# Columns of the first half ahead of the second half's sums, the mixer's four output units held, banks shifted, step projection split

**Profile.** One profiled execution on the slowest core, in us unless ns is written; L12 is line 12 of the kernel. 1 busy time (PEld: TensorE's weight loads), 2 busy tenths in 40 slices (PEclk: granted clock), 3 DMA queues, 4 the chain that ended last, 5 costly groups with the idle time before them and its releaser, 6 DMA issues.

```text
span 2142.7 us, 29966 instructions
## 1 busy us (share of the span) xinstructions
PE 1960.5 (91%) x12346; PEld 1557.1 (73%) x12346; DVE 1150.8 (54%) x1583; ACT 883.4 (41%) x1288; POOL 47.4 (2%) x99
## 2 busy tenths in 40 slices
PE   7988776776679999998999999999999999999998
PEld 7973221221158887998999888888878989998887
DVE  5751100110037656467865676476674769656763
ACT  5521000000035444467744554354444667435552
POOL 0010000000000000000000100000000000001000
PEclk9988777777889999999999999999999999999999
DMA  7477999999984554533445455455545434455552
GB/s 278 185 267 324 421 420 421 421 421 421 421 362 159 217 195 164 190 138 119 148 158 179 178 196 183 171 177 196 186 171 194 158 104 146 153 179 182 195 188 87
DMA packets 66900, 486.05 MB, mean 227 GB/s; under 512 B 7424, under 2 KB 7424, under 8 KB 8544
## 3 DMA queue, kind: packets, MB, share of 16 engines
q1 hardware_dynamic: 65632, 476.25, 58.5%
q0 software_dynamic: 1152, 8.16, 1.0%
HBM read 483.33 MB, written 1.05 MB: 226 GB/s over the span
## 4 chain that ended last, share of the span: by engine, by line
PE 73%; DMA 10%; SPq 7%; DVE 4%; ACT 4%; issue 2%; POOL 1%; DVEq 0%; ACTq 0%; POOLq 0%
PE bank L1540 19%; PE bank L1555 12%; PE bank L1640 11%; DMA work<-in_w_experts 10%; PE bank L1873 8%; PE bank L1553 7%; SPq L1440 6%; PE bank L1569 3%; PE bank L1551 2%; PE bank L1368 2%; PE bank L1398 1%; PE bank L1421 1%; PE bank L1091 1%; ACT work L2248 1%; ACT work L2317 1%
## 5 line engine op out<-in xcount | busy, mean ns | idle before, releaser
L1518 DVE TENSOR_TENSOR ring_parts<-ring,work_parts 128x2048 fp32r<-128x2048 f32 x188 | 430.1, 2290 | 238.1 <-ACT work_parts L1511 222.9
L1511 ACT ACTIVATE work_parts<-ring 128x2048 fp32r<-128x2048 f32 x168 | 320.8, 1912 | 217.4 <-PE bank L1640 80.0
L1540 PE MATMUL bank<-work_parts 128*128 128x256 f32 x1376 | 319.5, 285 | 1.2 <-DVE ring_parts L1518 1.2
L1540 PE MATMUL bank<-rows_parts,work_parts 128*128 128x256 f32 x864 | 248.1, 287 | 2.9 <-ACT work L2253 2.9
L1540 PE MATMUL bank<-rows_parts,ring_parts 128*128 128x256 f32 x864 | 246.2, 285 | 0.0
L1540 PEld LDWEIGHTS bank<-work_parts 128*128 128x128 f32 x1376 | 240.9, 193 | 1.7 <-issue 1.5
L1555 PE MATMUL bank<-work_parts 128*128 128x512 f32 x840 | 213.2, 393 | 0.0
L1553 PEld LDWEIGHTS bank<-work_parts,ring_parts 128*128 128x128 f32 x1280 | 174.6, 190 | 12.3
L1398 PE MATMUL bank<-work 128*32 128x512 f32 x640 | 124.9, 877 | 62.2 <-DMA work<-in_w_experts 62.2
L1553 PE MATMUL bank<-work_parts,ring_parts 128*128 128x256 f32 x1280 | 178.5, 282 | 0.0
L1540 PEld LDWEIGHTS bank<-rows_parts,work_parts 128*128 128x128 f32 x864 | 168.0, 194 | 7.0 <-ACT work L2253 3.7
(11 more groups left out here) (387 smaller groups left out, 3162.5 us busy)
## 6 DMA issues: line engine op xcount, KB each, us to landing
ring<-in_w_layers SPq DMA_DIRECT2D x242, 1024.0 KB, 4.9
work<-in_w_experts SPq DMA_DIRECT2D x136, 1024.0 KB, 26.9
ring<-in_w_experts SPq DMA_DIRECT2D x48, 1024.0 KB, 26.7
ring<-in_w_first SPq DMA_DIRECT2D x16, 1024.0 KB, 5.0
columns<-in_w_experts SPq DMA_DIRECT2D x8, 1024.0 KB, 26.6
work<-in_post POOLq DMA_DIRECT2D x3, 1024.0 KB, 4.8
work<-in_second POOLq DMA_DIRECT2D x1, 2944.0 KB, 11.6
work<-in_first SPq DMA_DIRECT2D x1, 1805.5 KB, 11.4
```

Of the source, the lines that this page charges most:

```text
L1511: act.activation(his[j % len(his)], m.ring[U.slot(names[j])], ACT.Copy).then_inc(F["unit_hi"], 1)
L1518: dve.tensor_tensor(m.ring_r[slot], m.ring[slot], his[j % len(his)].bitcast(F32), ALU.subtract).then_inc(F["unit_lo"], 1)
L1540: mm = pe.matmul(out, w, x, start=k + n == 0, stop=k == KT - 1 and n == 2)
```

**Starting point.**

| | us |
|---|---|
| median of three runs | 2141.86 (2141.74 to 2142.43) |
| profiled execution | 2144.49 |
| its span | 2142.7 |
| TensorE, mean granted clock | 0.941 |
| joins of the second block: last product ends | 813.97, 1188.09, 1380.29, 1572.37, 1944.56 |
| the second block starts | about 623 |

**Reference program.**

```python
for l in range(2):
    x = x + 0.5 * rmsnorm(swiglu(rmsnorm(x, ffn1_pre_g[l]), w_ffn1_in[l], w_ffn1_out[l]), ffn1_post_g[l])
    h = rmsnorm(x, mix_pre_g[l])
    (z, xbc, dt_raw, rq, rk, rv, rg, aq, ak, av, gate) = split(h @ w_in[l])
    ys = [ssd_mixer(z, xbc, dt_raw, ...), retention_mixer(rq, rk, rv, rg, ...), attention(aq, ak, av, ...)]
    gates = sigmoid(gate + b_gate[l])
    y = sum(gates[m] * (ys[m] @ w_branch[l][m]) for m in range(3)) @ w_out[l]
    x = x + rmsnorm(y, mix_post_g[l])
    x = x + 0.5 * rmsnorm(swiglu(rmsnorm(x, ffn2_pre_g[l]), w_ffn2_in[l], w_ffn2_out[l]), ffn2_post_g[l])
```

**Patch.**

- In `bridge_vector`, scaled(0) moves ahead of the sum of bank (0,1), and next_columns(0) ahead of the sum of bank (1,1). This holds for all joins of the second block but the one out of the experts.
- In `ffn_tensor` the transposes of half 1 move from ahead of unit 1 to between its two column groups, so that its first eight float32 products on half 0 come ahead of them.
- The mixer's last product goes through `out_rows`: all four banks claimed, all four units held; t = 0 first, in the order unit 0 and 2, then 1 and 3, then t = 1. The order of the sums follows. The high parts get homes for 20 units, given by `END_HOME`, and `END_READ` says what must be read before a home is written. VectorE's splits move two places ahead in the third branch, and the first unit of f2 is split behind the bridge and not ahead of it.
- Seven places of the deal of banks are skipped in f1, which makes 232.
- The step projection runs as split products on parts of its weights; `m.hT` is no longer written in the mixer, and the low part of its columns comes straight from the bank in two operations of 128x128.

Context lines and the counters are left out; changed lines are whole.

```diff
@@ -85,6 +85,8 @@
     for i, name in enumerate(jobs):
+        if name is None:
+            continue
         b = i % banks
@@ -134,7 +136,15 @@
 
-LAYER_JOBS = ([f"f1.n.{i}" for i in range(4)] + ffn_in_jobs("f1")
+SKIPPED = range(4, 18, 2)
+
+
+def with_skips(jobs):
+
+    return [n for job in jobs for n in ([None, job] if job in [f"f1.in.{i}.a" for i in SKIPPED] else [job])]
+
+
+LAYER_JOBS = ([f"f1.n.{i}" for i in range(4)] + with_skips(ffn_in_jobs("f1"))
               + [f"f1.out.{n}.{t}" for n in range(2) for t in range(2)]
@@ -165,6 +176,9 @@
              + [f"mx.out.{n}.{i}" for n in range(2) for i in range(2)])
+
+END_HOME = [(6, 4, 5)[j % 3] for j in range(14)] + [None, 3, 5, 6, 4, None]
+END_READ = [None] * 3 + END_SPLIT[:11] + ["b.0.2", "g.2.3", "g.2.3", "b.2.0", "b.2.1", "b.2.2"]
@@ -1556,12 +1570,14 @@
 
-def whole_half(pe, B, U, ps, m, job, unit, t, ready=None):
+def whole_half(pe, B, U, ps, m, job, unit, t, ready=None, between=None):
 
 
     pe.wait_ge(*U.landed(unit))
     w = m.ring[U.slot(unit)].rearrange("p (k n) -> p k n", k=KT)
     for c in range(2):
+        if between and c == 1:
+            between()
         out = ps[B.bank(job)][:, c * T + t * P:c * T + (t + 1) * P]
@@ -1622,9 +1638,8 @@
                [F.at(("whole", "whole_act")[i % 2], FFN_BEFORE[f] + i // 2 + 1) for i in range(4)])
-    turn_half(pe, B, ps, m, F, f, 1)
     B.claim(pe, jobs[1])
-    whole_half(pe, B, U, ps, m, jobs[1], units[1], 0)
+    whole_half(pe, B, U, ps, m, jobs[1], units[1], 0, None, lambda: turn_half(pe, B, ps, m, F, f, 1))
     whole_half(pe, B, U, ps, m, jobs[0], units[0], 1, [B.drained(f"{f}.n.{i}") for i in range(4)])
@@ -1721,18 +1736,17 @@
 
-OUT_ORDER = {"f1": ((0, 0), (1, 0), (0, 1), (1, 1)), "mx": ((0, 0), (0, 1), (1, 0), (1, 1)),
-             "f2": ((0, 0), (1, 0), (0, 1), (1, 1))}
+OUT_ORDER = ((0, 0), (1, 0), (0, 1), (1, 1))
 
 
 def squared(F, f, n, t):
 
-    return F.at(f"{f}.pss", OUT_ORDER[f].index((n, t)) + 1)
+    return F.at(f"{f}.pss", OUT_ORDER.index((n, t)) + 1)
 
 
 def bridge_scalar(act, m, ps, B, F, f, next_columns):
 
-    for n, t in OUT_ORDER[f]:
+    for n, t in OUT_ORDER:
         job = f"{f}.out.{n}.{t}"
@@ -1804,11 +1818,13 @@
 
-    for n, t in OUT_ORDER[f]:
+    for n, t in OUT_ORDER:
         job = f"{f}.out.{n}.{t}"
         c = slice(n * 512, (n + 1) * 512)
-        if (n, t) == (1, 1):
+        if (n, t) == (0, 1):
             scaled(0)
+        elif (n, t) == (1, 1) and next_columns:
+            next_columns(0)
         dve.wait_ge(*squared(F, f, n, t))
@@ -1818,8 +1834,6 @@
                                      op0=ALU.mult, op1=ALU.add).then_inc(F[f"{f}.x"], 1)
-    if next_columns:
-        next_columns(0)
     scaled(1)
@@ -1903,9 +1917,24 @@
 
+    def out_rows(held, ready):
+
+
+        for t in range(TT):
+            for n in range(2):
+                B.claim(pe, f"mx.out.{n}.{t}")
+        parts = {}
+        for u in range(2):
+            for n in range(2):
+                parts[n, u] = unit_parts(pe, m, U, F, "end", END_SPLIT, 16 + 2 * n + u, m.ehi_r, KT // 2)
+                part_rows(f"mx.out.{n}.0", parts[n, u], u, 0, held, ready if n == 0 else None)
+        for n in range(2):
+            part_rows(f"mx.out.{n}.1", parts[n, 0], 0, 1, held).then_inc(U.parts_sem, 1)
+            part_rows(f"mx.out.{n}.1", parts[n, 1], 1, 1, held)
+
     turn_half(pe, B, ps, m, F, "mx", 0)
     split_rows_by_half(["rq.0", "rq.1"], "mx", MIX_SPLIT, 0, m.mhi_r, moving,
-                       [[F.at("mx.cols", 4 * t + i + 1) for i in range(4)] for t in range(TT)],
+                       [[F.at("mx.cols", i + 1) for i in range(4)], [B.drained(f"mx.n.{i}") for i in range(4)]],
                        lambda: turn_half(pe, B, ps, m, F, "mx", 1))
@@ -1927,9 +1956,11 @@
     B.claim(pe, "dt")
-    wdt = m.lp["wdt"].rearrange("p (k n) -> p k n", k=KT)
+    pe.wait_ge(*F.at("wdt_lo"))
+    wdt = [w.rearrange("p (k n) -> p k n", k=KT) for w in m.wdt_r]
     for k in range(KT):
-        mm = pe.matmul(ps[B.bank("dt")][0:16, 0:T], wdt[:, k, :], m.hT[:, k, :], start=k == 0, stop=k == KT - 1)
+        for n, (w, x) in enumerate(passes_of([w[:, k, :] for w in wdt], [x[:, k] for x in moving])):
+            mm = pe.matmul(split(ps[B.bank("dt")][0:16, 0:T], TT), w, x, start=k + n == 0, stop=k == KT - 1 and n == 2)
     mm.then_inc(B.full("dt"), 1)
@@ -2118,10 +2149,7 @@
     branch(2)
-    summed = (m.yhi_r[0], m.sumlo_r)
-    split_rows(["mx.out.0.0", "mx.out.0.1"], "end", END_SPLIT, 16, m.ehi_r, summed,
-               [F.at("sum_lo", i + 1) for i in range(4)])
-    split_rows_by_half(["mx.out.1.0", "mx.out.1.1"], "end", END_SPLIT, 18, m.ehi_r, summed, (None, None), lambda: None)
+    out_rows((m.yhi_r[0], m.sumlo_r), [F.at("sum_lo", i + 1) for i in range(4)])
@@ -2158,6 +2186,7 @@
     mix_columns_scalar(act, m, ps, B, F, 1)
+    act.activation(m.wdt_r[0], lp["wdt"], ACT.Copy).then_inc(F["wdt_hi"], 1)
     for j in range(2, 6):
@@ -2334,8 +2363,12 @@
 
-        if j < len(END_SPLIT):
-            unit_hi(act, m, U, F, END_SPLIT, j, m.ehi_r)
+        if j >= len(END_SPLIT):
+            return
+        if END_READ[j]:
+            act.wait_ge(*B.filled(END_READ[j]))
+        act.wait_ge(*U.landed(END_SPLIT[j]))
+        act.activation(m.ehi_r[j], m.ring[U.slot(END_SPLIT[j])], ACT.Copy).then_inc(F["unit_hi"], 1)
@@ -2362,9 +2395,9 @@
         end_unit(j)
+    bridge_scalar(act, m, ps, B, F, "mx", next_columns)
     for j in range(NEXT_UNITS["mx"]):
         next_unit(j)
-    bridge_scalar(act, m, ps, B, F, "mx", next_columns)
@@ -2397,16 +2430,14 @@
     for i in range(4):
-        job, c, tokens = f"mx.n.{i}", slice(2 * i, 2 * i + 2), slice(t * P, (t + 1) * P)
+        job = f"mx.n.{i}"
         dve.wait_ge(*F.at("mx.hi", 4 * t + i + 1))
-        whole = dve.tensor_tensor(m.hT[:, c, tokens], half_of(ps, B, job, t), bc(m.lp["gmix"][:, c], [P, 2, P]), ALU.mult)
-        if t == 0:
-            step(whole)
-        else:
-            whole.then_inc(B.free(job), 1)
-            dve.wait_ge(*B.drained(job))
-        dve.tensor_tensor(m.mhlo_r[:, t, c, :], m.hT[:, c, tokens], m.mh_r[:, t, c, :].bitcast(F32),
-                          ALU.subtract).then_inc(F["mx.cols"], 1)
+        bank = half_of(ps, B, job, t)
+        for k in range(2):
+            kk = 2 * i + k
+            ins = dve.scalar_tensor_tensor(out=m.mhlo_r[:, t, kk, :], in0=bank[:, k, :], scalar=m.lp["gmix"][:, kk:kk + 1],
+                                           in1=m.mh_r[:, t, kk, :].bitcast(F32), op0=ALU.mult, op1=ALU.subtract)
+        ins.then_inc(F["mx.cols"] if t == 0 else B.free(job), 1)
@@ -2419,6 +2450,8 @@
     step(dve.tensor_scalar(m.hbg, lp["bgate"], 0.5, None, ALU.mult))
+    dve.wait_ge(*F.at("wdt_hi"))
+    dve.tensor_tensor(m.wdt_r[1], lp["wdt"], m.wdt_r[0].bitcast(F32), ALU.subtract).then_inc(F["wdt_lo"], 1)
     dve.memset(m.xpad[:, :, 0:3], 0.0).then_inc(F["pad"], 1)
@@ -2668,8 +2701,11 @@
                 low(1 + i, m.ylo_r[i], (m.yret, m.yatt)[i], m.yhi_r[i])
+        if b == 2:
+            end_unit(u + 4)
+            end_unit(u + 5)
         for i in range(4):
-            end_unit(u + 4 + i)
+            end_unit(u + (4 if b == 1 else 6) + i)
             branch(b, i)
@@ -2679,11 +2715,9 @@
                                          op1=ALU.subtract).then_inc(F["sum_lo"], 1)
-    for j in range(16 + AHEAD_UNITS, len(END_SPLIT)):
-        end_unit(j)
+    bridge_vector(dve, m, ps, B, F, "mx", m.post[:, 0:D], 1.0, next_columns)
     for j in range(NEXT_UNITS["mx"]):
         next_unit(j)
-    bridge_vector(dve, m, ps, B, F, "mx", m.post[:, 0:D], 1.0, next_columns)
@@ -2830,7 +2864,7 @@
     m.ylo_r = [split(area_r[:, i * UNIT:(i + 1) * UNIT], KT) for i in (0, 1)]
-    m.ehi_r = [area_r[:, i * UNIT:(i + 1) * UNIT] for i in (6, 4, 5)]
+    m.ehi_r = [hT_r if i is None else area_r[:, i * UNIT:(i + 1) * UNIT] for i in END_HOME]
     rt, zT, xdt, _ = [W.take(KT * T) for _ in range(4)]
@@ -2843,6 +2877,7 @@
     m.rv, m.aq, m.osqh = split(rv, TT), split(rv, KT), split(rv, 8)
+    m.wdt_r = [area_r[:, W.at + 1024 + i * P:W.at + 1024 + (i + 1) * P] for i in range(2)]
     rw = W.take(RET_H * 3 * P)
     m.rw, m.akv = split(rw, RET_H), rw[:, 0:512]
     conv = W.take(CONV_T * (T + 3) + CONV_T * T)
```

More of the change, by code:

```diff
@@ L159 @@
               + [f"f2.out.{n}.{t}" for n in range(2) for t in range(2)])
+assert len(LAYER_JOBS) % BANKS == 0
 MIX_SPLIT = ([f"{r}.{i}" for r in ("rq", "rk") for i in range(2)]
@@ L2697 @@
              "a_max": 2, "a_sink": 2, "a_sink_exp": 2, "a_exp": 32, "ap": 2, "ysum": 8})
-LAYER_PER.update({"unit_hi": SPLITS, "unit_lo": SPLITS, "mx.hi": 8, "mx.cols": 8, "turned": 12,
+LAYER_PER.update({"unit_hi": SPLITS, "unit_lo": SPLITS, "mx.hi": 8, "mx.cols": 4, "turned": 12,
                   "whole": 4, "whole_act": 4, "x_hi": 4, "x_lo": 4, "end_hi": 2, "end_lo": 2, "cs_copies": 3,
@@ L2702 @@
 LAYER_BEFORE = {f"f2.{n}": 2 for n in ("pss", "prstd", "x", "ss", "rstd", "xn")}
```

(2 more changed lines are left out.)

**Outcome.** Change in run time: -0.37%.

The changed kernel takes 2136.28 us (median of 8 runs, 2132.59 to 2137.42) against 2141.86 for the kernel before (8 runs, 2140.88 to 2144.73). The ratio is 0.9963 with a 95% interval of 0.9954 to 0.9973, so faster by 5.8 to 9.9 us; the medians differ by 5.6. A second comparison, run e9, gave 0.9962 (0.9948 to 0.9975). The forecast was 2134.7, a ratio of 0.9967. The profiled execution took 2136.40 and its span is 2134.6, against 2144.49 and 2142.7: 8.1 less each time. E is again the end of TensorE's last product of a stage.

A forecast was written before the change was run, and what follows sets the result against it. TensorE, busy 91% of the span, was taken as the bound. Gains 3.3 + 6.8 + 1.3 less 4.2 gave 7.2 us off, 2134.7 against the 2141.86 median; range 2130.5 to 2139.

The forecast's parts named there:

- step projection: In each mixer, 24 split products take 2.9 us instead of 16 records in 3.56: 0.66 saved, twice 1.3.
- S to E1: First transposes behind the experts to the first mixer's entry: no gain forecast at the join out of the experts.
- E2 to E3: Feed-forward behind the first mixer: first product 2.6 us earlier, plus 1.6 for a clock that stays up.
- E3 to E4: Next layer's first feed-forward: first product 1.8 us earlier, plus 1.5 for a clock that stays up, sum 3.3.
- E5 to end: Feed-forward behind the second mixer, to the span's end: first product 2.6 us earlier.
- I take 0.57 for a pair: Mixer's entry: VectorE's time for two new 128x128 column operations, 0.28 each; 0.7 as upper bound.
- The cost at the mixer's entries: Half-1 transposes 1.75 us later in second layer, 0.75 gained in first, two clock falls of 1.6: loss 4.2.
- Against that median: 2134.7.: Whole kernel: 7.2 us off the profiled execution, placed against the 2141.86 median of the runs.
- The held units: Mixer's end: half 0's rows ready 5 us early; with early columns, first product 2.6 us earlier per layer.
- Rival 1: Mixer's entry: the clock does not fall behind the longer wait, 3.2 us come back, 2131.5; chance 0.17.
- Rivals 2 and 3: Mixer's end: second-half columns late, 2138.9, chance 0.12; held units arrive late, 2147.5, chance 0.05.
- Rival 4: Three feed-forward entries: early columns do little, TensorE starts 1 us later than forecast, 2137.7; chance 0.08.

The follow-up runs named there:

- e9: The changed kernel, unedited, measured and profiled again: 2135.34 us, ratio 0.9962 to the kernel before.
- e3: The changed kernel plus twelve unused products at the mixer's entry, ahead of the half-1 transposes: 2131.43 us, ratio 0.9943 to the kernel before.
- e1: The kernel before, unedited, profiled a second time: 2139.61 us.
- e4: The changed kernel with the mixer's last product in the old order, units not held: 2136.02 us, ratio 0.9966 to the kernel before.
- e5: The changed kernel with half-1 transposes again ahead of the second whole unit at every feed-forward entry: 2136.20 us, ratio 0.9970 to the kernel before.

**Why the prediction was right.**

The forecast said 7.2 us off, and why at each join. Step by step, E times in us:

| step | forecast | profile after |
|---|---|---|
| mixer's entry, first product | E+2.35 | E+2.5 in both layers |
| mixer's entry, transposes of half 1 | E+8.75 | E+8.8 in both |
| wait ahead of them | 3.6 | 3.3 in both |
| fall of the clock behind it | in both | in both, here and in e9 |
| mixer's end, first product | E+1.0 | E+0.8 in both |
| next layer's entry, first product | E+1.8 | 1378.01 - 1376.26 = 1.75 |
| step projection | 2.9 | 927.32 - 924.51 = 2.81 |
| waits inside the last product, or ahead of half 1 at a feed-forward | none | none |

The rows of the step projection, a line's view (duration ns min/median/max, first and last start), for the earlier trace rows; 24 products per layer start 0.12 apart from 924.51, until the z columns start (L1554) at 927.32:

```profile
L1963 PE MATMUL bank<-rows_parts,work_parts x32: 276/276/361, 924.5 to 1677.8; 128*16 128x256 f32 x32
L1963 PE MATMUL bank<-work_parts x16: 276/276/276, 924.7 to 1677.7; 128*16 128x256 f32 x16
```

The pieces of the two profiles (table above) show the sum itself, term by term:

| piece | forecast, from its terms | after less before |
|---|---|---|
| S to E1 | 0 | -0.1 |
| first mixer | -0.75 + 1.6 - 0.66 = +0.2 | -0.1 |
| E2 to E3 | -2.6 - 1.6 = -4.2 | -4.3 |
| E3 to E4 | -3.3 | -3.3 |
| second mixer | +1.75 + 1.6 - 0.66 = +2.7 | +2.0 |
| E5 to end | -2.6 | -2.7 |

What missed, or needs more said:

- **"I take 0.57 for a pair"** of VectorE's 128x128 operation, from 0.28 each. One measured 0.341, as the nearest row's 0.345:

```profile
L2438 DVE SCALAR_TENSOR_TENSOR work_parts<-bank,work,rows_parts x32: 340/341/352, 816.1 to 1576.8; 128x128 fp32r<-128x128 f32 x32
```

  But the eight take 2.16 together, so one starts every 0.26 and overlaps the next, and a pair took 0.61 and not twice 0.341. The 0.57 was nearly right. The first product came 0.14 late from small parts: VectorE began at E+1.73 and not E+1.65, the pair took 0.04 more. The end of the columns came where it was put.
- **The cost at the mixer's entries** was put 1.0 too high in both layers together. A fall behind the long wait was put at 1.6 and cost 1.4 in the first layer (e3), and the step projection saved 0.75 and not 0.66. The rest, some 0.6, stays open.
- **"Against that median: 2134.7."** The gain was read against one profile and taken off a median over executions of both patterns. Against that profile the stretch is 8.5 shorter (1519.4 - 1510.8 before rounding), against e1 5.5. The falls at the five joins are not the difference, as they cost the same in both; it is the 1.4 ahead of E1 and the 1.6 inside the first mixer, which the sum didn't touch. Medians (5.6) and ratio (7.9) lie between the two, and so does 7.2. That the terms came right piece by piece is no luck; that the median lands within 1.6 us of the forecast is partly luck, since which pattern an execution shows had no row.
- **The held units** were given the mixer's end together with the early columns. Of the 2.8 there e4 gives them 0.8.
- Rival 1 (no fall behind the long wait) did not happen in the changed kernel, but e5 shows one such wait without a fall, so its chance was not idle. Rivals 2 and 3 did not happen: in the first layer's end VectorE's second-half columns are done at E+9.1 (forecast E+9.3), and there is no wait in the last product. Rival 4 neither.
- The Trainium skill, "TensorE: Matmul & The Clock Gate", section "What's actually happening", says that activity releases the throttle. e3 agrees: with useless products in the gap the fall behind it is gone in both layers (0.9943 against 0.9962). e5 has a gap of 3.29 without a fall, so here idleness was not followed by the lower clock every time.

**What to carry to other kernels.**

When a step is moved ahead in an in-order engine, price what now stands behind it: here one order of VectorE gained 1.8 to 2.6 at joins where TensorE had products to put into the gap, and lost 1.8 at the join where it had none. Cure that at the join, by splitting the step (what the next products need first, then the long chain) and by moving more independent products ahead of the wait, before giving the order up. And when a trace shows a lower clock, look at a second profile before counting it as gained, and cut both at the same places: the waits repeat to 0.02 us, the falls come in patterns, and a fall ahead of a wait on another engine may cost nothing.
